# Crossing the first two output groups after a residual, and one pass for two norms in a row

## The chip, the cores and the metric

The kernel runs on one core of one Trainium2 chip. The metric is the device time of one execution in microseconds (us). Five engines work side by side, each through its own program in order, and meet only at semaphores: PE (TensorE, matmuls into PSUM), ACT (ScalarE), DVE (VectorE), POOL (GpSimd) and SP, which here issues the loads.

## The reference, cut to what matters

A transformer block is followed by two more layers, all in float32, for 256 tokens of width 1024. What matters here is that every large product is fed by a norm of the residual stream `x`, and that the first block ends in a norm of its own:

```python
def rmsnorm(x, g):
    y = xf * lax.rsqrt(jnp.mean(xf * xf, axis=-1, keepdims=True) + EPS)
    return y * g
...
        x = x + mix                                              # w_out
        h2 = rmsnorm(x, ln2[i])
        x = x + jnp.square(jax.nn.relu(h2 @ w_mlp1[i])) @ w_mlp2[i]
        h3 = rmsnorm(x, ln3[i])
        x = x + jax.nn.sigmoid(h3 @ w_pg[i]) * (p[i] @ w_pp[i])
    return rmsnorm(x, ln_f)
...
    for i in range(DEPTH_2):
        h = h + 0.5 * swiglu_ffn(rmsnorm_2(h, ffn_norm1[i]), ...)
        m = rmsnorm_2(h, mix_norm[i])
        h = h + (conv_module(m, ...) if i == 0 else mla(m, ...))
        h = h + 0.5 * swiglu_ffn(rmsnorm_2(h, ffn_norm2[i]), ...)
    return rmsnorm_2(h, final_norm)
```

## The kernel before, in words

The program is a list of **phases**, each one product with its weight: `w_out`, `mlp1`, `mlp2`, `w_pg`, `w_pp`, then `ffn1_up0`, `ffn1_down0`, `pw1`, `pw2`, `ffn2_up0`, `ffn2_down0`, `ffn1_up1`, `ffn1_down1`, `mla_a` and so on. A phase has **groups** of 256 output columns, and a group has **blocks** of up to four chunks k of 128 rows of the weight; from width 1024 there are two blocks (chunks 0 to 3 and 4 to 7). PE works through a group's blocks, 8 pairs of matmuls each (L511, L513), into one of two PSUM banks, by the group's parity. It may begin a group only when `val_done` says that the group two before it has been taken out of that bank.

Weights come as a stream of blocks, numbered through the whole program. Each block goes through four hands: SP loads it into one of four buffers `raw` (L461), once `lo_done` says that the block four before it has been split; ACT rounds it to the high half (L786, "round"); DVE subtracts to get the low half (L980, "rest", which raises `lo_done`); PE uses both. ACT rounds seven blocks ahead of the group it is at and DVE does the rest five ahead: `ahead(p, g, j)` stands once per block in both programs, ahead of the group's own work.

When a group is done, ACT copies half of its bank (`lohalf`, L805), DVE adds the two halves (`total`, L1016, raising `val_done`), and the group's own work follows. In a phase that ends in a residual (`w_out`, `mlp2`, the `down` phases, `pw2`, `w_o`) that is: new `x` (L1083), and the next phase's input `xa` for two chunks, `x` times the norm's gain, split in high and low (`split_gained`, L995 and L998, which raise `ready` chunk by chunk); ACT squares `x` (L812), POOL adds the squares up (L1398). So four residual groups give the eight chunks of `xa`, and the next phase's first group waits for `ready` at each k.

The factor 1/rms of the norm is taken out of the product and multiplied in when a group is read: after the first group of the phase PE sums over partitions (`norm_sum_step`, L530), ACT takes the root (L819), DVE the reciprocal (`norm_step`, L1009). In ACT's and DVE's programs this stands behind the first group's `ahead` calls and ahead of its `lohalf` and `total`.

At the end of the first block the order is different: after `w_pp` the norm `ln_f` is finished in full (`norm_sum_step`, root, reciprocal), DVE writes the normed `x` (L1258 to L1261), splits it into `xa`, and `x` is squared again for the norm of `ffn1_up0`. The sequence by which ACT goes through a phase (DVE's is the same, with its own `ahead`):

```python
                    for g in groups:
                        for j in range(len(p.kns)):
                            ahead(p, g, j, None)
                        if g == 0 and p.name in norm_at:
                            norm_step(norm_at[p.name], token=p.name == "ha")
                        ...
                        evacuate(p, g, None, 0)
```

## Time and profile before

| | |
|---|---|
| median of three timed runs | 1808.83 us (1806.27 to 1810.58) |
| the profiled execution, first to last instruction | 1804.4 us |
| PE busy | 1591.9 us (88%), 8599 matmuls |
| DVE busy | 1242.7 us (69%) |
| ACT busy | 805.2 us (45%) |
| POOL busy | 76.6 us (4%) |
| moved from HBM | 257.21 MB, 143 GB/s over the span |
| mean granted TensorE clock | 0.931 |

The profile is of one execution of its own: its span of 1804.4 us is 4.4 us under the median of the timed runs, which also hold what lies around the span. PE is the engine with the most work and the others overlap it; where PE stands still, the rows say which engine and which tile it waited for. Times below are counted from the span's start.

### The profile page before, as it was taken

The page shows a single profiled execution, that of the slowest core. Times are in us where ns is not written, and L with a number is a line of the kernel's source. Part 1 is how long each engine was busy: PE and PEld are TensorE (multiplying, and loading weights), DVE is VectorE, ACT ScalarE, POOL GpSimd, SP SyncE. Part 2 cuts the span into 40 slices and gives each one's busy share as a digit, 9 for nine tenths or more (in the row PEclk, how much of TensorE's full clock was granted, in tenths as well). Part 3 has the DMA queues.
Part 4 walks back from the last instruction along what each step waited for, and adds up shares of the span by engine and source line. Part 5 has one row for each costly group of instructions (what it writes and reads, how often), then busy time and mean ns, then how long its engine had stood idle before and what let it go on. Part 6 is the DMA issues. An engine that isn't in the chain of part 4 may idle for free.

```text
span 1804.4 us, 23369 instructions
## 1 busy us (share of the span) xinstructions
PE 1591.9 (88%) x8599; PEld 1357.7 (75%) x8599; DVE 1242.7 (69%) x1667; ACT 805.2 (45%) x1093; POOL 76.6 (4%) x73
## 2 busy tenths in 40 slices
PE   4989998899999969998873899989999777799996
PEld 2878887778888748887762788878888655588885
DVE  4775765588876677776688777767766781387763
ACT  2562445544444535544821455445544441155541
POOL 2000000001000020001000100000000100010000
PEclk9998999999999969999986999999999895699998
DMA  4641663345565526555410366565555540056551
GB/s 129 187 135 47 197 190 121 94 140 169 181 195 191 169 78 190 183 172 181 138 49 0 118 193 187 168 198 165 185 166 161 157 134 0 24 164 186 172 182 55
DMA packets 267715, 259.48 MB, mean 144 GB/s; under 512 B 15336, under 2 KB 266582, under 8 KB 267627
## 3 DMA queue, kind: packets, MB, share of 16 engines
q1 hardware_dynamic: 267066, 256.46, 46.1%
q0 software_dynamic: 560, 1.85, 0.4%
q8 instruction: 55, 0.90, 0.2%
q14 instruction: 34, 0.27, 0.0%
HBM read 257.21 MB, written 1.07 MB: 143 GB/s over the span
## 4 chain that ended last, share of the span: by engine, by line
PE 61%; DVE 20%; DMA 7%; ACT 6%; issue 3%; POOL 1%; SPq 1%; POOLq 0%; DVEq 0%; ACTq 0%
PE ps L511 33%; PE ps L513 17%; DVE wsplit L980 4%; DMA raw<-in_ffn_w_dram 4%; DVE plain L1277 3%; PE ps L517 2%; DVE xa L998 2%; DVE val L1016 2%; PE misc L644 2%; ACT wsplit L786 2%; DMA raw<-in_w_mlp_dram 2%; ACT plain L923 1%; ACT lohalf L805 1%; PE ps L519 1%; PE misc L648 1%
## 5 line engine op out<-in xcount | busy, mean ns | idle before, releaser
L511 PE MATMUL ps<-xa,wsplit 128*128 128x512 f32 x2368 | 853.1, 404 | 42.3 <-DVE xa L998 35.0
L786 ACT CAST wsplit<-raw 128x1024 fp32r<-128x1024 f32 (+2 forms) x532 | 512.6, 972 | 512.9 <-DMA raw<-in_ffn_w_dram 224.6
L513 PE MATMUL ps<-xa,wsplit 128*128 128x256 f32 x2368 | 667.7, 282 | 0.0
L980 DVE TENSOR_TENSOR wsplit<-raw,wsplit 128x1024 fp32r<-128x1024 f32 (+2 forms) x532 | 583.1, 1132 | 72.8 <-ACT wsplit L786 64.9
L511 PEld LDWEIGHTS ps<-xa,wsplit 128*128 128x128 f32 x2368 | 451.6, 191 | 160.6 <-DVE xa L998 35.1
L511 PE MATMUL ps<-parts,wsplit 128*128 128x512 f32 x1328 | 474.8, 402 | 30.0 <-DVE parts L1003 20.9
L513 PEld LDWEIGHTS ps<-xa,wsplit 128*128 128x128 f32 x2368 | 453.5, 192 | 0.4
L513 PE MATMUL ps<-parts,wsplit 128*128 128x256 f32 x1328 | 374.0, 282 | 0.0
L1016 DVE TENSOR_TENSOR val<-ps,lohalf 128x512 f32<-128x512 f32 (+2 forms) x217 | 149.2, 688 | 284.9 <-ACT lohalf L805 283.8
L511 PEld LDWEIGHTS ps<-parts,wsplit 128*128 128x128 f32 x1328 | 253.6, 191 | 94.5 <-issue 21.9
L513 PEld LDWEIGHTS ps<-parts,wsplit 128*128 128x128 f32 x1328 | 254.5, 192 | 0.0
L805 ACT COPY lohalf<-ps 128x512 f32<-128x512 f32 (+1 forms) x217 | 125.7, 579 | 75.5 <-PE ps L513 67.7
L835 ACT ACTIVATE work<-t 128x512 f32<-128x512 f32 x48 | 30.4, 633 | 95.0 <-DVE t L1048 95.0
L1398 POOL TENSOR_TENSOR acc<-acc,sq 128x512 f32<-128x512 f32 x37 | 56.6, 1529 | 337.6 <-ACT sq L812 336.9
L812 ACT ACTIVATE sq<-x 128x512 f32<-128x512 f32 x44 | 27.7, 631 | 87.3 <-DVE x L1083 63.5
L517 PE MATMUL ps<-wsplit,xa 128*128 128x512 f32 x160 | 58.7, 410 | 5.4 <-DVE val L1016 5.4
L530 PE MATMUL misc<-acc,ones 128*128 128x256 f32 x56 | 20.8, 509 | 45.4 <-POOL acc L1398 43.0
L1395 POOL COPY acc<-sq 128x512 f32<-128x512 f32 x14 | 13.0, 927 | 1118.3 <-ACT sq L812 1118.3
L998 DVE SCALAR_TENSOR_TENSOR xa<-x,gain,xa 128x256 fp32r<-128x256 f32 x72 | 59.5, 867 | 1.3
L1277 DVE SCALAR_TENSOR_TENSOR plain<-plain,taps 128x256 f32<-128x256 f32 x150 | 59.9, 482 | 0.0
L530 PEld LDWEIGHTS misc<-acc,ones 128*128 128x128 f32 x56 | 13.2, 259 | 49.8 <-POOL acc L1398 44.8
L1003 DVE TENSOR_TENSOR parts<-work,parts 128x512 f32 (+1 forms) x64 | 44.3, 693 | 8.6 <-DVE parts L1002 2.8
(202 smaller groups left out, 977.7 us busy)
## 6 DMA issues: line engine op xcount, KB each, us to landing
raw<-in_ffn_w_dram SPq DMA_DIRECT2D x176, 512.0 KB, 4.4
raw<-in_w_in_dram SPq DMA_DIRECT2D x76, 512.0 KB, 4.5
raw<-in_ffn_w_dram SPq DMA_DIRECT2D x96, 384.0 KB, 3.8
raw<-in_w_mlp_dram SPq DMA_DIRECT2D x64, 512.0 KB, 4.5
raw<-in_conv_w_pw_dram SPq DMA_DIRECT2D x24, 512.0 KB, 4.4
raw<-in_ffn_w_dram SPq DMA_DIRECT2D x32, 256.0 KB, 3.1
raw<-in_w_o_gla_dram SPq DMA_DIRECT2D x8, 512.0 KB, 4.0
raw<-in_w_out_dram SPq DMA_DIRECT2D x8, 512.0 KB, 3.5
```

The source lines that it names most:

```text
L511: mm(o, wboth[:, 0, c * P:(c + 1) * P], mov.rearrange("p h t -> p (h t)"), start=st, stop=False, skip_group_check=True)
L513: last = mm(o[:, T:2 * T], wboth[:, 1, c * P:(c + 1) * P], mov[:, 0, :], start=False, stop=en, skip_group_check=True)
L517: mm(o, mov[:, 0, c * P:(c + 1) * P], wboth.rearrange("p h n -> p (h n)"), start=st, stop=False, skip_group_check=True)
L644: mm(o, q[:, t * P:(t + 1) * P], k[:, 0:(t + 1) * P], start=(n == 0), stop=False, skip_group_check=True)
L786: nc.scalar.copy(wsplit[:, slot, 0:kn, 0, 0:p.width], raw[:, s0 % RAW, 0:kn, 0:p.width]).then_inc(hi_done, 1)
L805: nc.scalar.copy(lohalf[:, G % 2, 0:nch, :], ps[:, G % 2, 0:nch, T:2 * T]).then_inc(lohalf_done, 1)
L980: TT(wsplit[:, slot, 0:kn, 1, 0:p.width], raw[:, s0 % RAW, 0:kn, 0:p.width], wsplit[:, slot, 0:kn, 0, 0:p.width].bitcast(F32), ALU.subtrac ...
L998: STT(dst[:, c, 1, :], src[:, c, :], gain[:, at + c:at + c + 1], dst[:, c, 0, :].bitcast(F32), ALU.mult, ALU.subtract).then_inc(ready, 1)
L1003: TT(dst[:, :, 1, :], src, dst[:, :, 0, :].bitcast(F32), ALU.subtract).then_inc(ready, n)
L1016: TT(val[0:nparts, 0:nch, :], ps[0:nparts, G % 2, 0:nch, 0:T], lohalf[0:nparts, G % 2, 0:nch, :], ALU.add).then_inc(val_done, 1)
L1277: ins = STT(o, upad[:, c, j:j + T], taps[:, c, j:j + 1], o, ALU.mult, ALU.add)
L1398: gp.tensor_tensor(acc[:, :, :], acc[:, :, :], sq[:, q % 2, :, :], ALU.add).then_inc(summed, 1)
```

## The change

Eight phases that read a residual get `cross=True`: `mlp1`, `w_pg`, the four `up` phases, `pw1` and `mla_a`. In them the blocks of groups 0 and 1 are taken in the order (0, first), (1, first), (0, second), (1, second), by all engines and by the stream of loads. A group's own work still stands at its last block, so ahead of it there are now three `ahead` calls where there were two, and one ahead of the second group's where there were two.

The norm at the end of the first block is no longer finished before `ffn1_up0`. A residual group of `w_pp` now splits the un-normed `x`, times the product of both gains (`gain_f1`), straight into `xa`; ACT squares `x` and also gain times `x`; POOL sums both in two accumulators; one norm step behind the first group of `ffn1_up0` gives both factors (`norm_step_lnf`), with a second root on ACT between two parts on DVE. `x` itself is normed after the second group of `ffn1_up0`, by eight instructions.

```diff
...
         yield list(range(first + per * turns, self.groups)), None
 
+    def order(self, groups):
+
+        if self.cross and groups and groups[0] == 0:
+            nk = len(self.kns)
+            yield from ((g, j) for j in range(nk) for g in (0, 1))
+            groups = groups[2:]
+        for g in groups:
+            for j in range(len(self.kns)):
+                yield g, j
+
     def block(self, g, j):
+        if self.cross and g < 2:
+            return self.block0 + 2 * j + g
         return self.block0 + g * len(self.kns) + j
 
 
...
+        add("mlp1", cols(a["w_mlp1"][0]), 16, K8, from_xa, ("relu2",), loop=(4, 4, 2), cross=True)
+        add("w_pg", cols(a["w_pg"][0]), 4, K8, from_xa, ("func", ACT.Sigmoid, 0), cross=True)
+                ("swiglu",), loop=(2, 4, 4), cross=True)
+        add("pw1", pair_cols(pw1[:, D:2 * D], pw1[:, 0:D]), 8, K8, from_xa, ("glu",), cross=True)
+        add("mla_a", cols(w_a), 3, K8, from_xa, ("keep_sq", 0), cross=True)
...
-            blocks += [(p, g, j) for g in range(p.groups) for j in range(len(p.kns))]
+            blocks += [(p, g, j) for g, j in p.order(list(range(p.groups)))]
-        for name, n in (("w_in", 4), ("mlp1", 4), ("w_pg", 4), ("ln_f", 4), ("ffn1_up0", 4), ("pw1", 4), ("conv", 4),
+        for name, n in (("w_in", 4), ("mlp1", 4), ("w_pg", 4), ("ln_f", 8), ("pw1", 4), ("conv", 4),
...
+                if name == "ln_f":
+                    for c in range(2):
+                        last = mm(misc[:, 3, T:2 * T], ones[:, :], acc_g[:, c, :], start=False, stop=(c == 1),
+                                  skip_group_check=True)
...
-                    for g in groups:
-                        product_group(p, g, None, 0, g == 0)
+                    for g, j in p.order(groups):
+                        product_block(p, g, j, None, 0, g == 0)
+                        if j < len(p.kns) - 1:
+                            continue
                         if g == 0 and p.name in norm_at:
                             norm_sum_step(norm_at[p.name], token=p.name == "ha")
...
-                if p.name == "w_pp":
-                    norm_sum_step("ln_f")
...
+                if name == "ln_f":
+                    dv_did(act, "lnf")
+                    act_fn(root[:, :], rstd[:, :], ACT.Sqrt, bias=consts[:, 0:1], scale=1.0 / D).then_inc(s_ac, 1)
+                    settle()
...
-                if kind in ("resid", "ple"):
+                if kind == "resid":
                     square_pair(pair_of[p.name], g, x[:, 2 * g:2 * g + 2, :])
+                if kind == "ple":
+                    q, at = pairs["ln_f"][0] + 2 * g, GAIN_AT["ln_f"] + 2 * g
+                    square_pair("ln_f", 2 * g, x[:, 2 * g:2 * g + 2, :])
+                    act.wait_ge(summed, q)
+                    for c in range(2):
+                        last = act_fn(sq[:, (q + 1) % 2, c, :], x[:, 2 * g + c, :], ACT.Square,
+                                      scale=gain[:, at + c:at + c + 1])
+                    last.then_inc(squared, 1)
...
-                    for g in groups:
-                        for j in range(len(p.kns)):
-                            ahead(p, g, j, None)
+                    for g, j in p.order(groups):
+                        ahead(p, g, j, None)
+                        if j < len(p.kns) - 1:
+                            continue
                         if g == 0 and p.name in norm_at:
                             norm_step(norm_at[p.name], token=p.name == "ha")
...
-                if p.name == "w_pp":
-                    norm_step("ln_f")
-                    for c in range(4):
-                        square_pair("ffn1_up0", c, x[:, 2 * c:2 * c + 2, :])
...
+            def norm_step_lnf():
+
+                v.wait_ge(norm_root, norms["ln_f"] + 1)
+                step(vec.reciprocal(rstd2[:, :], root[:, :]))
+                step(TT(rstd[:, :], misc[:, 3, T:2 * T], rstd2[:, :], ALU.mult))
+                done("lnf", TT(rstd[:, :], rstd[:, :], rstd2[:, :], ALU.mult))
+                ac_did(v, "lnf")
+                step(vec.reciprocal(rstd[:, :], root[:, :]))
+                TT(rstd[:, :], rstd[:, :], rstd2[:, :], ALU.mult).then_inc(norm_read, 1)
+                v.wait_ge(norm_read, norms["ln_f"] + 1)
...
-                    TT(xs, xs, t2[:, :, :], ALU.add).then_inc(new_x, 1)
-                    v.wait_ge(new_x, pairs[pair_of[p.name]][0] + g + 1)
+                    TT(xs, xs, t2[:, :, :], ALU.add).then_inc(new_x, 2)
+                    v.wait_ge(new_x, pairs["ln_f"][0] + 2 * g + 2)
+                    split_gained(xa[:, 2 * g:2 * g + 2, :, :], xs, 2 * g, 2, gain_f1)
...
-                    for g in groups:
-                        for j in range(len(p.kns)):
-                            ahead(p, g, j, None)
-                        if g == 0 and p.name in norm_at:
+                    for g, j in p.order(groups):
+                        ahead(p, g, j, None)
+                        if j < len(p.kns) - 1:
+                            continue
+                        if g == 0 and p.name == "ffn1_up0":
+                            norm_step_lnf()
+                        elif g == 0 and p.name in norm_at:
                             norm_step(norm_at[p.name], token=p.name == "ha")
...
+                        if p.name == "ffn1_up0" and g == 1:
+
+                            for c in range(NC):
+                                at = GAIN_AT["ln_f"] + c
+                                ins = STT(x[:, c, :], x[:, c, :], gain[:, at:at + 1], rstd2[:, :], ALU.mult, ALU.mult)
+                            step(ins)
...
-                if p.name == "w_pp":
-                    norm_step("ln_f")
-                    for c in range(4):
-                        xs = x[:, 2 * c:2 * c + 2, :]
-                        step(TT(t2[:, :, :], xs, bcast(rstd[:, :], 2), ALU.mult))
-                        at = GAIN_AT["ln_f"] + 2 * c
-                        TS(x[:, 2 * c, :], t2[:, 0, :], gain[:, at:at + 1], None, ALU.mult)
-                        TS(x[:, 2 * c + 1, :], t2[:, 1, :], gain[:, at + 1:at + 2], None, ALU.mult
-                           ).then_inc(new_x, 1)
-                        v.wait_ge(new_x, pairs["ffn1_up0"][0] + c + 1)
-                        split_gained(xa[:, 2 * c:2 * c + 2, :, :], xs, GAIN_AT["ffn_norm1_2"] + 2 * c, 2)
-                    done("lnf", vec.tensor_copy(stat[:, 6:7], consts[:, 0:1]))
...
-                    if c == 0:
-                        gp.tensor_copy(acc[:, :, :], sq[:, q % 2, :, :]).then_inc(summed, 1)
+                    to = acc_g if name == "ln_f" and c % 2 else acc
+                    if c == 0 or (name == "ln_f" and c == 1):
+                        gp.tensor_copy(to[:, :, :], sq[:, q % 2, :, :]).then_inc(summed, 1)
                     else:
                         pl.wait_ge(summed, q)
-                        gp.tensor_tensor(acc[:, :, :], acc[:, :, :], sq[:, q % 2, :, :], ALU.add).then_inc(summed, 1)
+                        gp.tensor_tensor(to[:, :, :], to[:, :, :], sq[:, q % 2, :, :], ALU.add).then_inc(summed, 1)
...
```

How it stands on ACT where `ffn2_down0` ends and `ffn1_up1` begins (`wsplit<-raw` is a round, `lohalf<-ps` the copy of a finished group, `sq<-x` the square of the residual, `root<-misc` the root of the norm). Before:

```order
L812 ACTIVATE sq<-x 128x512
L786 CAST wsplit<-raw 128x4x256 x2
L819 ACT_TABLE_LOAD
L819 ACTIVATE root<-misc,consts 128x256
L805 COPY lohalf<-ps 128x512
L835 ACT_TABLE_LOAD
L835 ACTIVATE work<-t 128x512
L786 CAST wsplit<-raw 128x4x256 x2
L805 COPY lohalf<-ps 128x512
```

After:

```order
L828 ACTIVATE sq<-x 128x512
L802 CAST wsplit<-raw 128x4x256 x3
L835 ACT_TABLE_LOAD
L835 ACTIVATE root<-misc,consts 128x256
L821 COPY lohalf<-ps 128x512
L855 ACT_TABLE_LOAD
L855 ACTIVATE work<-t 128x512
L802 CAST wsplit<-raw 128x4x256
L821 COPY lohalf<-ps 128x512
```

One round has moved from behind the root and the first group's `lohalf` to a place ahead of them. The other crossed phases read alike.

On DVE, from the last group of `w_pp` to the first of `ffn1_up0` (`wsplit<-raw,wsplit` is a rest, `val<-ps,lohalf` the total, `xa<-x,gain` the split). Before, with the last three of four equal pieces left out:

```order
L1090 TENSOR_TENSOR work<-val,plain 128x512
L1091 TENSOR_TENSOR x<-x,work 128x512
L1009 RECIPROCAL rstd<-root 128x256
L1258 TENSOR_TENSOR work<-x,rstd 128x512
L1260 TENSOR_SCALAR x<-work,gain 128x256
L1261 TENSOR_SCALAR x<-work,gain 128x256
L995 TENSOR_SCALAR xa<-x,gain 128x256 x2
L998 SCALAR_TENSOR_TENSOR xa<-x,gain,xa 128x256 x2
...
L980 TENSOR_TENSOR wsplit<-raw,wsplit 128x4x256 x2
L1009 RECIPROCAL rstd<-root 128x256
L1016 TENSOR_TENSOR val<-ps,lohalf 128x512
```

After:

```order
L1052 TENSOR_TENSOR val<-ps,lohalf 128x512
L1126 TENSOR_TENSOR work<-val,plain 128x512
L1127 TENSOR_TENSOR x<-x,work 128x512
L1020 TENSOR_SCALAR xa<-x,gain_f 128x256 x2
L1023 SCALAR_TENSOR_TENSOR xa<-x,gain_f,xa 128x256 x2
L1005 TENSOR_TENSOR wsplit<-raw,wsplit 128x4x256 x3
L1033 RECIPROCAL rstd<-root 128x256
L1034 TENSOR_TENSOR rstd<-misc,rstd 128x256
L1035 TENSOR_TENSOR rstd<-rstd 128x256
L1037 RECIPROCAL rstd<-root 128x256
L1038 TENSOR_TENSOR rstd<-rstd 128x256
L1052 TENSOR_TENSOR val<-ps,lohalf 128x512
```

The split now stands in the groups of `w_pp` themselves; the reciprocal, the normed `x` and the four splits between the phases are gone, and the norm behind three rests has two reciprocals.

## Rows read from the trace of the kernel before

**Rows 1.** Part 1 of the page: busy us, share of the span, instructions:

```profile
PE 1591.9 (88%) x8599; PEld 1357.7 (75%) x8599; DVE 1242.7 (69%) x1667; ACT 805.2 (45%) x1093; POOL 76.6 (4%) x73
```

**Rows 2.** Waits: who waited for whom; us in total, times, longest us:

```profile
PE ps L511 <- DVE xa L998: 35.0, 18, 7.5
```

**Rows 3.** ACT's timeline before ffn1_up1 (start, length in us, line, operation, [idle]):

```profile
1220.66 1.28 ACT L819 ACT_TABLE_LOAD   x1
1223.72 0.48 ACT L819 ACTIVATE root<-misc,consts 128x256 f32<-128x256 f32 x1 [1.78 <-PE misc L530]
...
1228.01 1.99 ACT L786 CAST wsplit<-raw 128x1024 fp32r<-128x1024 f32 x2
```

**Rows 4.** DVE's timeline, the same stretch:

```profile
1220.62 2.35 DVE L980 TENSOR_TENSOR wsplit<-raw,wsplit 128x1024 fp32r<-128x1024 f32 x2
1224.23 1.75 DVE L1009 RECIPROCAL rstd<-root 128x256 f32<-128x256 f32 x1 [1.26 <-ACT root L819]
1226.02 0.69 DVE L1016 TENSOR_TENSOR val<-ps,lohalf 128x512 f32<-128x512 f32 x1
```

**Rows 5.** PE's timeline, the same stretch; then line L511 from 1229 to 1238 us:

```profile
1219.33 0.79 PE L511 MATMUL ps<-xa,wsplit 128*128 128x512 f32 x1 [7.46 <-DVE xa L998]
...
1229.17 0.40 PE L511 MATMUL ps<-xa,wsplit 128*128 128x512 f32 x1
...
L511 PE MATMUL ps<-xa,wsplit x26: 395/398/403, 1228.8 to 1237.7; 128*128 128x512 f32 x26
```

**Rows 6.** L461's loads from 1221 to 1224 us, then the view of DMA issues:

```profile
DMA to landing us min/median/max: 3.8/4.0/4.2
...
raw<-in_ffn_w_dram SPq DMA_DIRECT2D x176, 512.0 KB, 4.4
...
raw<-in_w_pp_dram SPq DMA_DIRECT2D x4, 256.0 KB, 3.0
```

**Rows 7.** DVE's and PE's timelines at ffn2_up0 and at w_pg:

```profile
1028.23 2.35 DVE L980 TENSOR_TENSOR wsplit<-raw,wsplit 128x1024 fp32r<-128x1024 f32 x2
...
1035.60 0.39 PE L511 MATMUL ps<-xa,wsplit 128*128 128x512 f32 x1
...
604.18 2.35 DVE L980 TENSOR_TENSOR wsplit<-raw,wsplit 128x1024 fp32r<-128x1024 f32 x2
...
611.54 0.39 PE L511 MATMUL ps<-xa,wsplit 128*128 128x512 f32 x1
```

**Rows 8.** DVE and ACT at pw1, DVE at mla_a; the last from the chain:

```profile
857.13 2.36 DVE L980 TENSOR_TENSOR wsplit<-raw,wsplit 128x1024 fp32r<-128x1024 f32 x2
...
866.97 2.75 ACT L923 ACTIVATE logit<-ident,taps 128x128 f32<-128x128 f32 x9
...
1415.75 1.21 DVE L980 TENSOR_TENSOR wsplit<-raw,wsplit 128x1024 fp32r<-128x1024 f32 x1
...
1422.32 1.84 DVE wsplit L980 x2
```

**Rows 9.** A PE wait in pw1; then PE's busy time and clock in two stretches:

```profile
895.52 0.79 PE L511 MATMUL ps<-xa,wsplit 128*128 128x512 f32 x1 [4.50 <-DVE val L1016]
...
885.20:888.20 3.00, 3.00 (x19) 2.63 (x18) 2.50 (x3) 3.00 (x12) 0.00 (x0) 1.00 0.32 107
895.50:900.10 4.60, 4.58 (x17) 3.96 (x18) 3.86 (x5) 3.87 (x8) 0.00 (x0) 0.63 0.31 95
```

**Rows 10.** DVE's timeline from w_pp to ffn1_up0, then PE's:

```profile
636.12 0.69 DVE L1016 TENSOR_TENSOR val<-ps,lohalf 128x512 f32<-128x512 f32 x1 [0.86 <-ACT lohalf L805]
...
640.38 0.69 DVE L1016 TENSOR_TENSOR val<-ps,lohalf 128x512 f32<-128x512 f32 x1 [0.85 <-ACT lohalf L805]
...
653.60 0.62 DVE L995 TENSOR_SCALAR xa<-x,gain 128x256 fp32r<-128x256 f32 x2
654.26 1.90 DVE L998 SCALAR_TENSOR_TENSOR xa<-x,gain,xa 128x256 fp32r<-128x256 f32 x2
...
672.46 0.39 PE L511 MATMUL ps<-xa,wsplit 128*128 128x512 f32 x1
```

More of the change, by code:

```diff
@@ L324, in program @@
                    "ffn2_down0": "ffn1_up1", "ffn1_down1": "mla_a", "w_o": "ffn2_up1", "ffn2_down1": "final"}
-        norm_at = {"gla_q": "w_in", "mlp1": "mlp1", "w_pg": "w_pg", "ffn1_up0": "ffn1_up0", "pw1": "pw1",
+        norm_at = {"gla_q": "w_in", "mlp1": "mlp1", "w_pg": "w_pg", "ffn1_up0": "ln_f", "pw1": "pw1",
                    "ffn2_up0": "ffn2_up0", "ffn1_up1": "ffn1_up1", "mla_a": "mla_a", "ffn2_up1": "ffn2_up1",
@@ new lines, in product_block @@
+                s = p.block(g, j)
+                slot = s % RING
+                pe.wait_ge(lo_done, lin(s + 1, RING if i is not None else 0, i))
+                for kk in range(p.kns[j]):
+                    k = p.k0[j] + kk
+                    if first:
+                        pe.wait_ge(ready, p.ready + k + 1)
+                    mov = p.moving(k)
+                    wboth = wsplit[:, slot, kk, :, :]
+                    for c in range(p.width // P):
+                        o = ps[:, bank, c, :]
+                        st, en = k == 0, k == nk - 1
+                        if p.layout == "F":
+                            mm(o, wboth[:, 0, c * P:(c + 1) * P], mov.rearrange("p h t -> p (h t)"),
+                               start=st, stop=False, skip_group_check=True)
+                            last = mm(o[:, T:2 * T], wboth[:, 1, c * P:(c + 1) * P], mov[:, 0, :],
+                                      start=False, stop=en, skip_group_check=True)
+                        else:
+                            mm(o, mov[:, 0, c * P:(c + 1) * P], wboth.rearrange("p h n -> p (h n)"),
+                               start=st, stop=False, skip_group_check=True)
+                            last = mm(o[:, T:2 * T], mov[:, 1, c * P:(c + 1) * P], wboth[:, 0, :],
+                                      start=False, stop=en, skip_group_check=True)
@@ L523, in norm_sum_step @@
+                last.then_inc(used, 1)
             def norm_sum_step(name, width=2, token=False):
@@ L1228, in _ @@
                         continue
[L1229 to L1232 removed]
+                    for g, j in p.order(groups):
+                        ahead(p, g, j, None)
[4 more added lines that the diff above has]
+                        elif g == 0 and p.name in norm_at:
                             norm_step(norm_at[p.name], token=p.name == "ha")
```

57 lines of the change are left out of this document (15 added, 42 removed).

## The prediction, made before the changed kernel was run

> **What bounds the kernel now.** The order of reading was: busy shares, waits, timelines of the engines around the waits, then the order of instructions on ACT and DVE. The shares say PE: busy for 88% of the span, DVE for 69%, ACT for less than half [rows 1]. So what counts is where PE stands still and whether an edit moves that. The waits name the target of the change: PE waits for DVE's split of `xa` 35.0 us in 18 waits, the longest 7.5 [rows 2]. These are the first groups behind a residual, where the last two chunks of `xa` come late. At ffn1_up1 PE stands for 7.46 us and goes on at 1219.33 [rows 5].
>
> The crossing gives PE one block of group 1 to do in that stall. A block is 8 pairs of matmuls; 26 firsts of a pair start within 8.9 us [rows 5], 0.36 us apart, so a block is 2.9 us, and so much less stands between the stall and the third group. What the chain has to show is whether the third group can then start earlier. It needs its bank, which group 0 held, so it needs group 0's `total` on DVE, which needs the norm's factor: root on ACT, reciprocal on DVE. At ffn1_up1 the root starts at 1223.72 [rows 3], the reciprocal at 1224.23, the `total` ends at 1226.71 [rows 4], and the third group starts at 1229.17 [rows 5]. So before, the bank was free 2.5 us ahead of PE: PE's own work set the third group. The slack of this norm chain is only 2.5 us, and the change touches the chain.
>
> **What the crossing puts ahead of the root.** On ACT three rounds now stand ahead of the root where there were two, on DVE three rests ahead of the reciprocal. Which rounds? ACT is seven blocks ahead, so for the phase's blocks 0, 1, 2 it rounds blocks 7, 8, 9 of the phase; DVE does the rests of 5, 6, 7. There are four `raw` buffers, so block 9's load can be issued only once block 5's rest is done, and that is the first rest, which DVE starts behind the residual's last split. Before, blocks 7 and 8 had been released long ago, and block 9's round stood behind the root: the trace shows it so, the two rests start at 1220.62 [rows 4], and the next two rounds stand on ACT at 1228.01, behind the root and `lohalf` [rows 3]. After, the root waits for: rest 1.2 (half of 2.35) [rows 4], issue and landing 0.2 + 3.8 (the shortest of the loads there) [rows 6], round 1.0 (half of 1.99), table load 1.28, and the root itself 0.48 [rows 3]. That is 8.0 us from the first rest's start to the root's end. Then reciprocal 1.75 and `total` 0.69 [rows 4], and some 0.2 for hand-overs: the third group can start 10.6 us after the first rest. Everything queued behind the root on ACT (`lohalf`, activation) and behind the reciprocal on DVE waits with it.
>
> The landing is the largest term. The view of DMA issues has a median of 4.4 us for these 512 KB, the stretch itself 3.8 to 4.2 [rows 6]; I take 3.8, since the stretch is the place in question, and keep 3.3 and 4.5 as bounds. The Trainium skill, "SBUF — State Buffer", section "The DMA setup-cost knee", gives a fixed cost of about 2 us and the bytes at the full rate; by that formula 512 KB would be some 3.2 us, an estimate of that page, and the sum below would be about 3.6 us smaller. The row disagrees, and the row is used.
>
> **The boundaries one by one** (third group's start after the first rest, before; then the difference).
> - ffn2_up0: rests at 1028.23, third group at 1035.60, so 7.4 [rows 7]; 10.6 makes +3.2. mlp1 and ffn2_up1 read the same in the same views (7.4): three places, +9.5.
> - ffn1_up1: 1229.17 − 1220.62 = 8.55 [rows 4, 5]; +2.05.
> - w_pg: 604.18 to 611.54, 7.4 [rows 7]. Here the order has no table load ahead of the root, and the load that is waited for is one of w_pp, 256 KB with 3.0 us [rows 6], its round of half the size. Rest 1.2, load 3.1, round 0.6, root 0.5, reciprocal 1.75, `total` 0.7, hand-overs 0.3: 8.15; +0.8.
> - mla_a: a chain of rests ended it before, at 1424.16 (1422.32 + 1.84) [rows 8]. After, group 0's `total` ends at about 1415.75 + 10.55 = 1426.3, and one more pass of 0.7 and one rest of 1.2 [rows 4] stand ahead of the same point: 1428.2; +4.0.
> - pw1: ACT's work on diagonals bounds this phase; it starts them at 866.97 [rows 8]. After, `total` ends at 857.13 + 10.55 = 867.7, then one DVE pass 0.7, an activation 0.6 (estimate, from the root's 0.48 at half the columns), a round 1.0, a `lohalf` 0.6: 870.2; +3.2.
>
> Sum: 9.5 + 2.05 + 0.8 + 4.0 + 3.2 = +19.5 us. That PE isn't what ends there: at ffn1_up1 it has `xa` whole at about 1220.6, then at most two blocks (5.9) and the norm sum (about 0.9) remain: 1227.4, against 1220.62 + 10.6 = 1231.2 for the bank. PE thus waits anew, for DVE's `val`, 3 to 5 us.
>
> **The clock.** A new wait can cost more than its length. After a wait of 4.50 us on DVE's `val` the granted clock of the next 4.6 us was 0.63, against 1.00 in a busy stretch ahead of it [rows 9]: between the levels of 1.2 and 2.4 GHz, so of 4.6 us some 1.6 were lost. New waits of 4.2 (mlp1), 4.8 and 4.9 us (ffn2_up0, ffn2_up1) are of that kind: 3 × 1.6 = +4.8. The one of some 3.8 at ffn1_up1 I count at 0, with 1.6 as its bound. The Trainium skill, "TensorE: Matmul & The Clock Gate", section "Loop structure matters more than you think", says that a wait for DMA between matmuls lets PE fall to its low clock each time; by that rule ffn1_up1 would pay too, 1.6 us more, and it speaks against this change, whose new wait hangs on a load.
>
> **The merged norm.** Behind `w_pp` four splits stood in a row, the last pair from 653.60 (0.62) and 654.26 (1.90) [rows 10], and PE reached ffn1_up0's third group at 672.46. Now each split stands in its own group of `w_pp`. Those groups come every 4.26 us (636.12, 640.38) [rows 10], so group 0's `total` was at 640.38 − 3 × 4.26 = 627.6. After, a period holds on DVE three passes of 0.69, the two split steps 0.62 and 1.90 (1.2 where nothing slows it, like a rest of twice the columns) and a rest of 1.2: 5.1 to 5.8, I take 5.6. Last group's `total`: 627.6 + 16.8 = 644.4; passes and split 4.6: 649.0, where the rests start. To the root's end 8.0, as above: 657.0. Then two reciprocals 3.5, a second root 0.5, two short passes 0.8, `total` 0.7, hand-overs 0.6: 663.1. That is 9.3 us earlier; PE stands longer than 4.5 us there, so less 1.6: −7.7. The eight steps that norm `x` lie on DVE beside PE's third group: 0, bound 1.2. POOL's sums, eight in w_pp where there were four, run beside (POOL is busy for 76.6 us in all [rows 1]): 0, but see the last rival.
>
> **Sum.** +19.5 + 4.8 − 7.7 = +16.6 us. Against the profiled execution: 1804.4 + 16.6 = 1821.0. The median of the runs lies 4.4 above that span, so 1825. With landings of 3.3, no cold clock and a period of 5.2 it is +6 (1815); with 4.5, the cold price at every place and a period of 5.8 +24 (1833).
>
> **The rivals.**
> - *Faster: the third group isn't held.* If block 9's load were issued some 5 us earlier than I read it (released by something other than the first rest behind the split), the root would start as before, and PE would have the block that fills the stall. Its worth: seven boundaries at about 1.5 us of the 2.9 (the slack of 2.5 caps it) make −10, and ffn1_up0's third group would come right behind its fourth block, at about 657, −15. −25: 1784. For it speaks that the stalls are real, 35.0 us [rows 2]; against it the two rounds that stand at 1228.01 although ACT had time after 1224.2 [rows 3]. It decides if the loads have landed before the root's turn.
> - *Paid back.* While PE waits, DMA, ACT and DVE gain a lead, and stalls further on in the phase shrink by what was lost; no cold clock. +2, 1811. Against it: the rings hold a fixed number of blocks, so the lead can't grow by much.
> - *Slower still.* In w_pp the added splits on DVE and the doubled sums on POOL hinder one another, period over 6.5: the last group comes 2.7 later and the merge gives −5 or less, and every new wait pays for the clock. +25, 1834.
>
> **Chances.** Forecast 0.74, third group not held 0.08, paid back 0.08, slower still 0.10. About 0.2% (3.6 us) is what a measurement of this kernel can tell from no change. Faster is the first rival and a quarter of the second, 0.10; same most of the second and the forecast's lowest end, 0.06; slower the rest, 0.84. The range runs from the paid-back case to the middle of the last: 1810 to 1835, which leaves out some 0.15.
>
> **What would show it.** Right: ACT's last round ahead of each root waits for its load, and the root ends 8 us after the first rest; PE has a wait of 3 to 5 us for DVE's `val` ahead of the third group at mlp1, ffn2_up0, ffn2_up1 and ffn1_up1, with a lower clock behind it; ffn1_up0's third group is at about 663, w_pp's period at 5.6. Wrong: the root starts while block 9 is still on its way, or PE reaches the third group without a wait; then the first rival is what happened.

## The result, and the profile after

The changed kernel is slower: 1831.9 us median (1829.1 to 1833.8), the kernel before on the same chip 1808.3 us; ratio 1.0117, interval 1.0092 to 1.0142. The forecast was 1825 us, the range 1810 to 1835. The profiled execution spans 1832.1 us, 27.7 us more than that of before; the medians differ by 23.6, so some 4 us of what the two profiles show are not in the medians.

The busy times hardly moved, part 1 of the page of after against [rows 1]: PE has 12.7 us more of the same 8599 matmuls (the low clock below and the slower pace of the last section), the rest is standing still.

```profile
PE 1604.6 (88%) x8599; PEld 1372.3 (75%) x8599; DVE 1246.2 (68%) x1666; ACT 807.7 (44%) x1097; POOL 75.2 (4%) x73
```

The waits of PE, us in total, times, longest: of the 35.0 us for `xa` that the change was after [rows 2], 3.6 are left. But PE now waits 69.0 us for DVE's `val`, the last row below being that of before. That is the bank of a group that hasn't been read yet. 31.5 us of it stand ahead of the eight third groups. Another 19.0 stand ahead of the crossed block of group 1, whose bank still holds the residual's last group: there the old stall goes on under another name.

```profile
PE ps L523 <- DVE val L1052: 69.0, 24, 9.2
...
PE ps L523 <- DVE xa L1023: 3.6, 3, 2.5
```

```profile
PE ps L511 <- DVE val L1016: 13.0, 9, 4.5
```

Where the third group is held shows best at ffn1_up1, the place of [rows 3 to 5]. ACT's timeline (start, length, line, operation, idle before and its releaser):

```profile
1233.12 1.99 ACT L802 CAST wsplit<-raw 128x1024 fp32r<-128x1024 f32 x2
1240.22 1.05 ACT L802 CAST wsplit<-raw 128x1024 fp32r<-128x1024 f32 x1 [5.11 <-DMA raw<-in_ffn_w_dram]
1241.29 1.28 ACT L835 ACT_TABLE_LOAD   x1
1242.59 0.47 ACT L835 ACTIVATE root<-misc,consts 128x256 f32<-128x256 f32 x1
```

Two rounds are done, the third stands 5.11 us for its load, and table load and root stand behind it. DVE, same columns: three rests, then 4.53 us of waiting for the root, reciprocal, `total`:

```profile
1235.08 3.48 DVE L1005 TENSOR_TENSOR wsplit<-raw,wsplit 128x1024 fp32r<-128x1024 f32 x3
1243.09 1.75 DVE L1045 RECIPROCAL rstd<-root 128x256 f32<-128x256 f32 x1 [4.53 <-ACT root L835]
1244.88 0.69 DVE L1052 TENSOR_TENSOR val<-ps,lohalf 128x512 f32<-128x512 f32 x1
```

From the first rest's start (1235.08) to the root's end (1243.06) it is 8.0 us, as forecast, and PE's third group starts at 1245.70, 10.6 us behind the first rest. PE's two waits at this boundary:

```profile
1231.15 0.79 PE L523 MATMUL ps<-xa,wsplit 128*128 128x512 f32 x1 [5.30 <-DVE val L1052]
...
1245.70 0.79 PE L523 MATMUL ps<-xa,wsplit 128*128 128x512 f32 x1 [3.64 <-DVE val L1052]
```

The first, 5.30 us, stands ahead of the crossed block of group 1, for the bank of the residual's last group; the second is the new one. So of the 7.46 us for `xa` [rows 5] only some 2 were won, and 3.64 lost again. Behind the second, the windows of busy time (columns: stretch, its length, busy us of PE, PEld, DVE, ACT, POOL with their instructions, granted clock, DMA share, GB/s):

```profile
1242.10:1245.70 3.60, 0.00 (x0) 0.00 (x1) 2.54 (x3) 2.71 (x4) 0.00 (x0) 0.84 0.13 44
1245.70:1251.20 5.50, 5.50 (x17) 4.73 (x18) 4.43 (x7) 3.00 (x4) 0.00 (x0) 0.50 0.32 95
```

The granted clock is 0.50 of full speed, the lower of its two levels throughout, and a block that takes 2.9 to 3.1 us elsewhere takes 5.5.

The same reading at the other places, from the first rest behind the residual to the third group's start, before, after and as forecast, in us, with the first block of the third group after:

| | before | after | forecast | first block |
|---|---|---|---|---|
| mlp1 | 7.45 | 10.52 | 10.6 | 4.60 |
| w_pg | 7.36 | 7.92 | 8.15 | 3.09 |
| ffn2_up0 | 7.36 | 10.81 | 10.6 | 4.61 |
| ffn1_up1 | 8.55 | 10.63 | 10.6 | 5.48 |
| mla_a | 8.18 | 10.63 | 10.6 | 4.24 |
| ffn2_up1 | 7.44 | 10.85 | 10.6 | 5.48 |
| ffn1_up0 | 8.51 | 15.57 | 14.1 | 5.48 |

At ffn1_up0 the third group starts at 672.06 where [rows 10] has 672.46. The whole execution was 4.69 us behind by the start of w_pp, so the merged norm won 5.1 us where 9.3 were forecast, and the clock took 2.5 of them. Of the 4.2 us that are missing, 2.7 were lost inside w_pp: the totals of its four groups are 5.60, 6.92 and 6.95 us apart (the last from 644.81 to 651.76), where 5.6 were forecast and [rows 10] has 4.26. Another 1.1 was lost in the first rest behind the last split: three rests take 4.58 us here and 3.48 at ffn1_up1. That rest releases the load, and the root ends 9.15 us after its start instead of 8.0.

```profile
644.81 0.68 DVE L1052 TENSOR_TENSOR val<-ps,lohalf 128x512 f32<-128x512 f32 x1
...
647.70 1.91 DVE L1023 SCALAR_TENSOR_TENSOR xa<-x,gain_f,xa 128x256 fp32r<-128x256 f32 x2
649.53 2.30 DVE L1005 TENSOR_TENSOR wsplit<-raw,wsplit 128x1024 fp32r<-128x1024 f32 x1
651.76 0.68 DVE L1052 TENSOR_TENSOR val<-ps,lohalf 128x512 f32<-128x512 f32 x1
...
656.49 4.58 DVE L1005 TENSOR_TENSOR wsplit<-raw,wsplit 128x1024 fp32r<-128x1024 f32 x3
```

POOL in one of these periods, and beside the three rests:

```profile
647.75 1.58 POOL L1435 TENSOR_TENSOR acc<-acc,sq 128x512 f32<-128x512 f32 x1 [3.95 <-ACT sq L828]
649.47 1.28 POOL L1435 TENSOR_TENSOR logit<-logit,sq 128x512 f32<-128x512 f32 x1
...
656.43 1.29 POOL L1435 TENSOR_TENSOR logit<-logit,sq 128x512 f32<-128x512 f32 x1
```

The rest that starts with POOL's second sum takes 2.30 us, where one by itself takes 1.2 [rows 4]; the split's second step takes 1.91 while the first sum runs. The Trainium skill, "SBUF — State Buffer", section "Who interferes with whom", says that a DVE instruction with two inputs in SBUF and a GpSimd instruction that reads SBUF can't run together: one waits until the other has finished. The trace agrees: that sum ends at 650.75 and the rest 1.08 us later, about its own length.

### The profile page after: what moved, and what is told of

It reads as the page before. It is cut to its first block, busy times and chain, and to the rows that moved or that the text cites. A ratio compares the mean times of both kernels' runs of the same rounds, so it can differ in the third digit from the quotient of the medians.

```text
span 1832.1 us, 23365 instructions
## 1 busy us (share of the span) xinstructions
PE 1604.6 (88%) x8599; PEld 1372.3 (75%) x8599; DVE 1246.2 (68%) x1666; ACT 807.7 (44%) x1097; POOL 75.2 (4%) x73
## 4 chain that ended last, share of the span: by engine, by line
PE 60%; DVE 20%; DMA 8%; ACT 6%; issue 4%; POOL 1%; SPq 0%; POOLq 0%; ACTq 0%; DVEq 0%
PE ps L523 33%; PE ps L525 17%; DMA raw<-in_ffn_w_dram 5%; DVE wsplit L1005 3%; DVE plain L1313 3%; DVE xa L1023 2%; PE ps L529 2%; DVE val L1052 2%; PE misc L660 2%; ACT wsplit L802 2%; ACT plain L952 1%; ACT lohalf L821 1%; PE ps L531 1%; PE misc L664 1%; DVE rstd L1045 1%
## 5 line engine op out<-in xcount | busy, mean ns | idle before, releaser
L523 PE MATMUL ps<-xa,wsplit 128*128 128x512 f32 x2368 | 869.1, 409 | 66.2 <-DVE val L1052 61.4
L525 PE MATMUL ps<-xa,wsplit 128*128 128x256 f32 x2368 | 677.2, 286 | 0.0
L523 PEld LDWEIGHTS ps<-xa,wsplit 128*128 128x128 f32 x2368 | 460.3, 194 | 184.4 <-DVE val L1052 45.2
L525 PEld LDWEIGHTS ps<-xa,wsplit 128*128 128x128 f32 x2368 | 462.8, 195 | 0.3
L1435 POOL TENSOR_TENSOR acc<-acc,sq 128x512 f32<-128x512 f32 x34 | 52.1, 1532 | 333.2 <-ACT sq L828 332.5
L1023 DVE SCALAR_TENSOR_TENSOR xa<-x,gain,xa 128x256 fp32r<-128x256 f32 x64 | 52.6, 863 | 1.1
L1045 DVE RECIPROCAL rstd<-root 128x256 f32<-128x256 f32 x12 | 21.0, 1753 | 41.7 <-ACT root L835 41.6
L542 PE MATMUL misc<-acc,ones 128*128 128x256 f32 x52 | 16.6, 448 | 36.2 <-POOL acc L1435 34.9
```

The lines of the kernel that those rows point to most:

```text
L523: mm(o, wboth[:, 0, c * P:(c + 1) * P], mov.rearrange("p h t -> p (h t)"), start=st, stop=False, skip_group_check=True)
L525: last = mm(o[:, T:2 * T], wboth[:, 1, c * P:(c + 1) * P], mov[:, 0, :], start=False, stop=en, skip_group_check=True)
L1023: STT(dst[:, c, 1, :], src[:, c, :], by[:, at + c:at + c + 1], dst[:, c, 0, :].bitcast(F32), ALU.mult, ALU.subtract).then_inc(ready, 1)
L1045: vec.reciprocal(dst[:, :], root[:, :]).then_inc(norm_read, 1)
L1435: gp.tensor_tensor(to[:, :, :], to[:, :, :], sq[:, q % 2, :, :], ALU.add).then_inc(summed, 1)
```

## The experiments

Theory: the third `ahead` that the crossing puts ahead of the norm step ties the root to the round trip of a load, and that costs the time, with a low clock behind each new wait. The kernel before, run beside each set, had medians of 1807.1 to 1809.7 us, and ratios are to that. Rivals: the merged norm costs it; the crossed order of PE itself costs it; the added round and rest cost it as work.

The cuts of edits below show the place that matters, against the changed kernel where nothing else is said.

**The crossing alone.** Only the crossing; the norm after w_pp and ffn1_up0's own as before:

```diff
-                        if g == 0 and p.name == "ffn1_up0":
-                            norm_step_lnf()
-                        elif g == 0 and p.name in norm_at:
+                        if g == 0 and p.name in norm_at:
...
+                if p.name == "w_pp":
+                    norm_step("ln_f")
```

> The crossing alone, the norm at the end of the first block left as before. If the crossing puts the norm chain behind a load's round trip, this is slower than the changed kernel: the traces before and after give +29 us over the seven other crossed phases, and ffn1_up0, which keeps its old first part, should pay some 4 more: 1838 to 1843 us, with PE waits of 3 to 5 us for DVE's val ahead of third groups. If the merged norm were what costs, the crossing alone would lie within 4 us of the kernel before.

1830.5 us, ratio 1.0113 (1.0094 to 1.0132). The time is 8 us under what was expected and the same as the full change, within what the runs can tell; the profiled execution, 1842.0 us, was the longest of the five. In the trace ffn1_up0 pays 2.5 us where 4 were expected, and the other boundaries together about as much as after. The crossing is what makes the kernel slower.

**The merged norm alone.**

```diff
-        add("mlp1", ..., loop=(4, 4, 2), cross=True)
+        add("mlp1", ..., loop=(4, 4, 2))
```

and the same at the other seven.

> The merged norm alone, nothing crossed. My theory: the load that the second round ahead of the root needs is released by the last rest inside w_pp, so no round trip stands behind the last split; counted from the changed kernel's trace (last split's end, two rests, root, two reciprocals, total) the third group of ffn1_up0 starts about 12 us earlier than before: 1794 to 1800 us. The rival, that the longer groups of w_pp (6.95 us each in the changed kernel's trace against 4.26) eat the gain: 1803 to 1810 us.

1801.8 us, ratio 0.9953 (0.9934 to 0.9972): faster, just outside either expectation. In its trace PE takes 1.3 us more for w_pp, and from its end the third group of ffn1_up0 starts 10.8 us earlier; up to the end of that phase PE lost 4.8 us again (2.0 by a slower pace, see the last section, the rest in short waits for `val`). The waits for `xa` are as before:

```profile
PE ps L523 <- DVE xa L1023: 31.8, 15, 7.2
...
PE ps L523 <- DVE val L1052: 22.5, 16, 4.2
```

**Norm first.** Everything as in the change, but on ACT and DVE the third `ahead` stands behind the norm step and the evacuation of group 0:

```diff
+                        late = p.cross and g == 0 and j == len(p.kns) - 1
-                        ahead(p, g, j, None)
+                        if not late:
+                            ahead(p, g, j, None)
...
                         evacuate(p, g, None, 0)
+                        if late:
+                            ahead(p, g, j, None)
```

> The changed kernel with one thing turned: on ACT and DVE the third ahead of a crossed phase stands behind the first group's norm step and evacuation, so two stand ahead of the root as before the change. My theory (the round trip ahead of the root is the cost): third groups start 6.6 to 7.2 us after the first rest instead of 10.8, no new cold clock there, and the merged norm keeps its 12 us: 1788 to 1797 us. The rival, that the crossing itself costs (PE's order, and the bank of group 1 that isn't free yet): 1822 us or more.

1805.7 us, ratio 0.9963 (0.9941 to 0.9986): the loss is gone, 26 us for the place of one call, which speaks against PE's crossed order as the cost. DVE and PE at ffn2_up0 show it:

```profile
1030.32 2.35 DVE L1009 TENSOR_TENSOR wsplit<-raw,wsplit 128x1024 fp32r<-128x1024 f32 x2
1034.39 1.75 DVE L1049 RECIPROCAL rstd<-root 128x256 f32<-128x256 f32 x1 [1.72 <-ACT root L835]
1036.18 0.69 DVE L1056 TENSOR_TENSOR val<-ps,lohalf 128x512 f32<-128x512 f32 x1
```

```profile
1037.00 0.49 PE L523 MATMUL ps<-xa,wsplit 128*128 128x512 f32 x1 [0.42 <-DVE val L1056]
```

The third group starts 6.7 us after the first rest, PE waits 0.42, and its first block takes 3.1 us. But it isn't the gain that was expected. The third groups come only 0 to 1.5 us earlier than before at the crossed boundaries (2.6 at pw1, which gives them back within the phase). At mlp1, ffn2_up0 and ffn2_up1 the norm chain with two rests ahead lets them start 6.6 to 6.7 us after the first rest, where PE's own work had it at 7.4: the crossing can't win more than this difference. At ffn1_up1 and mla_a PE is what ends, at 8.5 us (8.55 and 8.2 before): at ffn1_up1 the root waits 4.05 us for PE's norm sum, and PE had stood 4.64 us for the bank of the residual's last group. At ffn1_up0 6.1 us were won and not 12, with 12.1 us from the first rest to the third group and a low clock (first block 5.3).

**Rests six ahead, in the changed kernel.** One constant; three `ahead` still stand ahead of the norm step:

```diff
-REST_AHEAD = 5
+REST_AHEAD = 6
```

> The changed kernel with DVE's rests six blocks ahead instead of five. The number of rounds and rests ahead of the norm step is the same, three, but the load that the third round needs is released by a rest ahead of the residual's last group, some 7 us earlier. If the load's round trip is the cost, the waits ahead of the third groups go: 1793 to 1806 us. If it is the added work of a third round and a third rest ahead of the root, 1822 us or more.

1775.4 us, ratio 0.9801 (0.9781 to 0.9821). Work ahead of the root is the same as in the change, the load is released one rest earlier, and the loss turns into a gain: the round trip it was, not the work. ACT and DVE at ffn1_up1:

```profile
1208.59 2.93 ACT L802 CAST wsplit<-raw 128x1024 fp32r<-128x1024 f32 x3
1211.54 1.28 ACT L835 ACT_TABLE_LOAD   x1
1213.35 0.48 ACT L835 ACTIVATE root<-misc,consts 128x256 f32<-128x256 f32 x1 [0.53 <-PE misc L542]
```

```profile
1205.88 0.69 DVE L1052 TENSOR_TENSOR val<-ps,lohalf 128x512 f32<-128x512 f32 x1 [0.76 <-ACT lohalf L821]
...
1210.56 3.48 DVE L1005 TENSOR_TENSOR wsplit<-raw,wsplit 128x1024 fp32r<-128x1024 f32 x3
1213.96 1.74 DVE L1045 RECIPROCAL rstd<-root 128x256 f32<-128x256 f32 x1
```

The three rounds follow one another without a wait for a load, and the root waits 0.53 us for PE's norm sum and for nothing else. But the time is 18 us below the expected range, which has to have a second source. It shows in the `total` of the residual's last group: at 1205.88 here, 2.2 us after PE's end of that group, and at 1215.96 before, 8.3 us after it. In DVE's timeline of before, the next phase's first rests wait for rounds, and the `total` 3.03 us for ACT's `lohalf`, which stands behind rounds that wait for loads (ACT's rows below it):

```profile
1207.12 1.23 DVE L980 TENSOR_TENSOR wsplit<-raw,wsplit 128x1024 fp32r<-128x1024 f32 x1 [2.93 <-ACT wsplit L786]
...
1215.96 0.69 DVE L1016 TENSOR_TENSOR val<-ps,lohalf 128x512 f32<-128x512 f32 x1 [3.03 <-ACT lohalf L805]
```

```profile
1206.03 1.05 ACT L786 CAST wsplit<-raw 128x1024 fp32r<-128x1024 f32 x1 [5.54 <-DMA raw<-in_ffn_w_dram]
...
1213.03 1.04 ACT L786 CAST wsplit<-raw 128x1024 fp32r<-128x1024 f32 x1 [1.36 <-DMA raw<-in_ffn_w_dram]
...
1215.35 0.58 ACT L805 COPY lohalf<-ps 128x512 f32<-128x512 f32 x1
```

**The control: rests six ahead in the kernel before.** The same line changed in the kernel before:

```diff
-REST_AHEAD = 5
+REST_AHEAD = 6
```

> The kernel before with DVE's rests six blocks ahead instead of five and nothing else: the control to the run of the changed kernel with six. In that run the last residual group of a down phase got its total 2.2 us after PE's end, against 8.3 us in the kernel before. If six ahead helps by itself, through shorter waits for xa behind the three down phases (about 5 us at each), it gives 1790 to 1797 us here. If it helps only by taking the round trip from the crossed order, it gives 1804 us or more.

1785.9 us, ratio 0.9894 (0.9856 to 0.9932), somewhat better than expected. By itself the earlier release gives about 21 us: PE's third groups come 5 to 8 us earlier behind the three down phases, and the waits for `xa` shrink from 35.0 [rows 2] to 20.3:

```profile
PE ps L511 <- DVE xa L998: 20.3, 22, 5.1
...
PE ps L511 <- DVE val L1016: 13.9, 8, 4.7
```

**Merged norm and rests six ahead, not crossed.** The two edits together:

```diff
-REST_AHEAD = 5
+REST_AHEAD = 6
...
-                ("swiglu",), loop=(2, 4, 4), cross=True)
+                ("swiglu",), loop=(2, 4, 4))
```

> The merged norm and rests six blocks ahead, nothing crossed. Against the run with crossing, merge and six ahead (1775 us) it gives what the crossing is worth once the round trip is gone. From that run's trace, third groups come 1 to 3 us earlier at six boundaries: about 8 us, so 1781 to 1787 us here. If the crossing is worth nothing even then: 1773 to 1778 us.

1778.5 us, ratio 0.9833 (0.9808 to 0.9858). Between this and the crossed one (1775.4, in another set) lie 3 us, less than the spread of the runs: that the crossing is worth something once the load is early is not shown.

**Both cures.** The edit of *norm first* and, with it:

```diff
-REST_AHEAD = 5
+REST_AHEAD = 6
```

> Crossing, merged norm, rests six blocks ahead, and the third ahead behind the first group's norm step. Where the crossing with six ahead still waits for a load ahead of a root, only ffn1_up0 is left by its trace (a wait of 4.16 us ahead of the third group); with the norm step first that one should go: 1768 to 1773 us. If the order of the third ahead no longer matters once the load is early: 1774 to 1779 us.

1774.0 us, ratio 0.9818 (0.9763 to 0.9873), on the edge between the two cases. Against 1775.4 without *norm first*, the times show no worth of the order once the load is early; that there is none is not shown. It beats both kernels, as all three runs with six ahead above do. The wait at ffn1_up0, which by the first case should go, stayed (4.15 us), without a load in its chain: the first root ends at 657.05, the second starts 2.74 us later, a reciprocal and two passes in between, and a second reciprocal, a pass and the `total` follow. The two factors one behind the other are what is left there. ACT's two roots:

```profile
656.58 0.47 ACT L835 ACTIVATE root<-misc,consts 128x256 f32<-128x256 f32 x1 [1.56 <-PE misc L546]
659.80 0.51 ACT L842 ACTIVATE root<-rstd,consts 128x256 f32<-128x256 f32 x1 [2.74 <-DVE rstd L1039]
```

**Rests seven ahead.** The kernel of *both cures* with one more:

```diff
-REST_AHEAD = 6
+REST_AHEAD = 7
```

> The same with rests seven blocks ahead, as far as the rounds. If the gain of six ahead is that loads are released earlier, and loads still end waits at the down phases, seven gives some more: 1760 to 1768 us. If with seven each rest stands waiting for ACT's round of the same block, and the evacuation of a finished group behind it, it loses: 1780 us or more.

1796.7 us, ratio 0.9935 (0.9910 to 0.9960): worse than six, as its second case had it; 13 us are lost by the end of `gates` in the first block already. That the rests stand behind rounds there is its likely cause, but it was not followed further.

**POOL's sums in w_pp.** In the changed kernel three of eight sums are left out but for one column, so the norm of ffn1_up0 lacks them.

```diff
-                    if c == 0 or (name == "ln_f" and c == 1):
+                    if name == "ln_f" and c % 2 and c > 1:
+                        pl.wait_ge(summed, q)
+                        gp.tensor_copy(to[:, 0, 0:1], sq[:, q % 2, 0, 0:1]).then_inc(summed, 1)
+                    elif c == 0 or (name == "ln_f" and c == 1):
```

> The changed kernel with three of POOL's eight sums in w_pp left out but for one column, so that the norm of ffn1_up0 isn't right. If POOL's sums are what slows DVE's splits and rests there (rests of 2.30 us against 1.22 when POOL is still), the period of w_pp's groups falls from 6.95 to 5.6 to 6.1 us and ffn1_up0's third group starts some 3 us earlier. If DVE's own work sets the period, it stays above 6.7 us.

One execution, 1823.7 us; ffn1_up0's third group starts 3.1 us earlier from w_pp on than in the changed kernel. DVE, then POOL:

```profile
642.05 0.68 DVE L1052 TENSOR_TENSOR val<-ps,lohalf 128x512 f32<-128x512 f32 x1
...
644.94 1.92 DVE L1023 SCALAR_TENSOR_TENSOR xa<-x,gain_f,xa 128x256 fp32r<-128x256 f32 x2
646.78 1.21 DVE L1005 TENSOR_TENSOR wsplit<-raw,wsplit 128x1024 fp32r<-128x1024 f32 x1
647.91 0.68 DVE L1052 TENSOR_TENSOR val<-ps,lohalf 128x512 f32<-128x512 f32 x1
```

```profile
644.99 1.58 POOL L1438 TENSOR_TENSOR acc<-acc,sq 128x512 f32<-128x512 f32 x1 [3.96 <-ACT sq L828]
646.70 0.20 POOL L1433 COPY logit<-sq 128x1 f32<-128x1 f32 x1
```

The period is 5.86 us (642.05 to 647.91), the rest beside the short copy 1.21, and the split beside the full sum still 1.92. So POOL's second sum costs DVE 1.1 us in each of the last two periods and in the first rest behind them, which takes 1.21 here as well. That the first sum costs 0.7 is read from rows alone (1.92 beside it, 1.23 in w_pp's first period, where POOL only copies), and no run tested it.

**The low clock.** Small matmuls into an unused PSUM bank fill the wait ahead of the third group:

```diff
+                        if (g, j) == (1, 1) and p.name in WARM:
+                            for _ in range(WARM[p.name]):
+                                mm(misc[:, 1, 0:P], ones[:, :], ident[:, :], start=True, stop=True)
```

The first fill had ten, ahead of group 2, which in three of the four phases stands in a loop that the edit didn't reach:

> The changed kernel with ten small matmuls into an unused PSUM bank ahead of the third group's first block at mlp1, ffn2_up0, ffn1_up1 and ffn2_up1, so that PE works through most of the new wait. If a low clock behind the wait is a cost of its own, the third groups' first blocks go from 4.6, 4.6, 5.5 and 5.5 us to about 2.9 and the kernel gains 6 to 9 us on the changed kernel: 1822 to 1827 us. If not, it stays at 1830 us or more.

1826.8 us, ratio 1.0099 (1.0072 to 1.0127), which decides nothing: the fill was at mlp1 alone. There it covered 2.4 us, 1.9 stayed idle, and the granted clock behind it was low all the same, with a first block of 4.6 us as in the change. Its windows (fill, idle, first block and what follows):

```profile
430.20:432.70 2.50, 2.50 (x22) 2.33 (x21) 0.58 (x1) 2.47 (x5) 0.00 (x0) 1.00 0.73 251
432.70:434.60 1.90, 0.07 (x1) 0.00 (x0) 1.86 (x2) 1.90 (x3) 0.00 (x0) 1.00 0.02 4
434.60:439.40 4.80, 4.75 (x18) 4.06 (x19) 4.56 (x7) 0.34 (x1) 0.00 (x0) 0.64 0.06 12
```

The second had the place above, and twice as many as would fit, since each stands in the trace as two of 0.11 us and takes 0.22, not 0.12:

> The changed kernel with 29 to 74 small matmuls (0.12 us each by the run before this) into an unused PSUM bank behind the second group at mlp1, ffn1_up0, ffn2_up0, ffn1_up1 and ffn2_up1, enough to fill the whole wait ahead of the third group. If the low clock behind the wait is a cost of its own, the granted clock stays at 1.00 there, the first blocks of the third groups go from 4.6, 5.5, 4.6, 5.5 and 5.5 us to about 2.9, and the kernel gains some 10 us on the changed kernel: 1819 to 1825 us. If the clock falls for another reason, they stay as they are, and the time at 1829 us or more.

1844.1 us, ratio 1.0213 (1.0158 to 1.0269): the third groups started late by the overrun, and their first blocks took 3.0 to 3.1 us. So the expectation on the clock held and that on the time didn't. The third, with 19, 42, 20, 16 and 20 matmuls:

> The changed kernel with the filling matmuls of the run before this, 16 to 42 at the five places, so that they end about when the wait ends (one takes 0.22 us by that run; there they had been twice too many). The low clock alone is taken away: first blocks of the third groups 3.0 to 3.1 us instead of 4.6 to 5.5, so 1.5 to 2.4 us at each of five places, 10 us in all: 1818 to 1824 us against 1828 to 1834 for the changed kernel. If the fill costs as much as it saves, or the lost time comes back as waits further on: 1828 us or more.

1825.4 us, ratio 1.0088 (1.0063 to 1.0112), 1.4 us outside the expectation. First blocks took 3.0 to 3.1 us at all five, 10.1 us less in all than in the changed kernel, and the third groups ended 1.2 to 2.8 us earlier each behind the first rest, 9.4 us in all. The medians differ by 6.5, and the intervals of the two ratios overlap: the rows show the gain, the time alone doesn't. This profile ran at the slower pace of the last section in more phases, and at pw1 and mla_a, which had no fill, its first blocks took 4.6 and 5.5 us against 3.0 and 4.2. At ffn1_up1, the fill and the first block behind it:

```profile
1246.00:1249.20 3.20, 3.20 (x31) 3.20 (x31) 2.46 (x3) 2.39 (x4) 0.00 (x0) 1.00 0.08 26
1249.30:1252.30 3.00, 3.00 (x20) 2.65 (x19) 2.11 (x3) 2.39 (x4) 0.00 (x0) 1.00 0.02 5
```

So of the 24 us by which the change is slower some 6 to 10 are, as an estimate from these differences, the low clock behind the new waits.

## Why the prediction was right, and where its sizes were off

- **Which rounds stand ahead of the root, and that the third waits for a load released by the first rest**: right, to a quarter of a microsecond (7.95 to 8.2 us to the root's end, 10.5 to 10.85 to the third group at five boundaries). Showing its cause took two runs: the third `ahead` moved behind the norm step, and the load released a rest earlier with the three left in place. Either removes the loss.
- **The landing of 3.8 us** was the right choice between its ends: in the change the load at ffn1_up1 landed 3.74 us after its issue.
- **The new waits** ahead of the third group: 4.12 at mlp1, 4.41 and 4.49 at ffn2_up0 and ffn2_up1, 3.64 at ffn1_up1, against 4.2, 4.8, 4.9 and 3.8.
- **The clock**, forecast at 1.6 at three places and nothing at ffn1_up1: mis-sized. The fill runs price it at 1.2 to 2.8 us at five places, and mla_a's first block of 4.24 us, behind a wait of 2.34, is a sixth that had no fill. At ffn1_up1 the wait of 3.64 us, which was counted at 0, cost 2.7, among the most; PE had already stood 5.30 us at the block before. The rule that the prediction quoted from the Trainium skill, "TensorE: Matmul & The Clock Gate", section "Loop structure matters more than you think", speaks of a long wait and would have counted it; the trace agrees with it there: granted clock 0.50 behind that wait.
- **The merged norm**, forecast at −9.3 and −7.7 with the clock: the term that was furthest off. The period of w_pp was put at 5.6 us by adding DVE's durations, and measured 5.60 once and then 6.92 and 6.95. A slowed split (1.90) was in the rows and was taken into account; that the rest beside POOL's second sum would be slowed as well was left to the last rival ("period over 6.5"), and it is what happened, in w_pp and once more at the rest that releases the load: −5.1, and −2.3 once the low clock behind the wait is counted.
- **pw1 and mla_a**: +3.8 and +3.0 against +3.2 and +4.0. The terms given for pw1 add up to 870.6 and not 870.2, so +3.6.
- **The sum**: over the eight boundaries, each up to the end of its third group (pw1 and mla_a up to their own end), the profile's terms come to +26.5 us where +16.6 was forecast. 5.4 of the difference are the merged norm, and 4.0 are ffn1_up1 and ffn2_up1 (+3.8 and +7.0 against +2.05 and +4.8), the low clock above all. By the medians the change costs 23.6.
- **Which case it was**: the crossing went as forecast, but w_pp and the clock went as in the last rival, *slower still*, which had a chance of 0.10: a period over 6.5, a merge worth −5, a low clock behind the new waits (all but those of 1.30 us at w_pg and 2.03 at pw1). The measured 1831.9 lies 2 us from that rival's 1834 and 7 from the forecast of 1825.
- **That PE isn't what ends at the third group**: right; at the five boundaries its fourth block ends 6.4 to 8.3 us after the first rest, and PE then waits 2.3 to 4.5 us for the bank.
- **Paid back** didn't happen: but for the pace (last section), what a boundary loses stays lost until the end.
- What the prediction didn't see: that the block which was to fill the stall needs a bank too. Group 1's is held by the residual's last group until its `total`, and the last `xa` is made from that same late `total`; so PE stood 5.30 us where it had stood 7.46, and 19.0 us over the eight boundaries. The first rival counted 1.5 us won at seven boundaries; in *norm first* it is 0 to 1.5 (2.6 at pw1, given back within the phase).
- Nor did it see that the same round trip already set the end of the down phases in the kernel before. [rows 5] show the wait of 7.46 us for `xa`; the question why the split was so late would have led to the rests that wait for loads ahead of the last `total`, and to the gain of 21 us that needs no crossing.

## What to carry to other kernels

When an edit puts one more step of a load-ahead stream ahead of a serial step, don't count its duration, but ask which buffer its load waits for and which instruction frees that buffer: here one cast of 1.0 us cost a root 5 us of waiting. Filling an engine's wait wins only as far as the chain behind that wait is shorter; the bank, not the data, was the next thing late. And before reordering around a stall, try the distance between the steps of the stream: one constant gave 21 us by itself, and of the two parts of the change without it only the merged norm gave a gain, some 8 us.

## What the runs showed of the hardware that was not expected

PE ran long stretches at one of two paces, with the granted clock at 1.00 in both. In ffn2_up0, busy throughout, the kernel before did 579 matmuls in 100 us, the changed one 568:

```profile
1040.00:1140.00 100.00, 100.00 (x579) 87.42 (x578) 75.54 (x90) 52.04 (x64) 0.00 (x0) 1.00 0.61 187
```

```profile
1055.00:1155.00 100.00, 100.00 (x568) 86.76 (x567) 74.55 (x89) 51.50 (x62) 0.00 (x0) 1.00 0.59 180
```

It changes from phase to phase and from run to run and goes with no edit: worked out from the first and the last matmul of a loop in which PE hardly waits, a block takes 2.77 or 2.83 us in every kernel run here, and ffn2_up0 of the merged norm alone has 2.77 as before. Over the two phases ffn2_up0 and ffn2_down0 it makes 3.2 us. So two profiles can differ by several us that belong to no edit, and the terms above are differences across a boundary, which this hardly touches. What sets the pace was not found out.
